# First layer's counted loop over extra blocks placed ahead of the fixed expert steps

**Trace summary.** One profiled execution on the slowest core, in us unless ns is written; L12 is line 12 of the kernel. 1 busy time (PEld: TensorE's weight loads), 2 busy tenths in 40 slices (PEclk: granted clock), 3 DMA queues, 4 the chain that ended last, 5 costly groups with the idle time before them and its releaser, 6 DMA issues.

```text
span 2227.5 us, 29410 instructions
## 1 busy us (share of the span) xinstructions
PE 1938.1 (87%) x11797; PEld 1049.0 (47%) x11798; DVE 837.9 (38%) x1748; ACT 393.9 (18%) x797; POOL 268.4 (12%) x246
## 2 busy tenths in 40 slices
PE   3987978999899998989896769877889999989894
PEld 1464763568644443434342337663664444434432
DVE  2454562438322222222221455453373233323234
ACT  0322323320111111111110014323221001001000
POOL 1120220013111111111111411110020000000000
PEclk9899998999999999999997879988999999999998
DMA  8215141865289999999974722111149999998971
GB/s 292 71 38 180 66 149 57 313 235 238 76 320 403 420 415 397 400 401 362 422 315 170 323 89 76 50 43 57 54 191 389 421 418 416 381 416 336 421 289 47
DMA packets 128655, 565.62 MB, mean 254 GB/s; under 512 B 18216, under 2 KB 51768, under 8 KB 77576
## 3 DMA queue, kind: packets, MB, share of 16 engines
q1 hardware_dynamic: 104624, 497.92, 56.6%
q0 software_dynamic: 18560, 64.19, 7.4%
q10 hardware_dynamic: 5336, 1.64, 0.3%
HBM read 550.48 MB, written 26.84 MB: 259 GB/s over the span
## 4 chain that ended last, share of the span: by engine, by line
PE 66%; DMA 14%; DVE 10%; issue 4%; POOL 2%; ACT 2%; ACTq 2%; SPq 1%; DVEq 0%; POOLq 0%
PE bank L798 62%; DMA U<-in_moe_w 5%; DVE U L1728 5%; DMA hT<-in_moe_w 2%; DMA EW<-in_moe_w 2%; ACT U L1451 2%; ACTq L1456 2%; PE bank L1262 1%; POOL rout L623 1%; PE bank L1072 1%; DMA U<-y_dram 1%; PE bank L1255 1%; DMA ring<-in_moe_w 1%; DMA U<-mod_dram 1%; DVE X L1788 0%
## 5 line engine op out<-in xcount | busy, mean ns | idle before, releaser
L798 PE MATMUL bank<-U 128*32 128x512 f32 (+9 forms) x5080 | 956.5, 404 | 81.4 <-DVE U L1728 23.6
L798 PEld LDWEIGHTS bank<-U 128*128 128x128 bf16 (+6 forms) x5080 | 427.0, 131 | 413.6 <-issue 321.4
L1451 ACT ACTIVATE U<-bank 128x512 f32<-128x512 f32 (+6 forms) x502 | 237.1, 498 | 1432.9 <-PE bank L798 1278.6
L798 PE MATMUL bank<-ring,U 128*32 128x512 f32 (+3 forms) x1720 | 436.0, 558 | 11.5 <-DMA hT<-in_moe_w 5.9
L798 PE MATMUL bank<-EW,U 128*32 128x512 f32 (+2 forms) x888 | 332.0, 618 | 18.2 <-DMA U<-in_moe_w 10.0
L2198 DVE SCALAR_TENSOR_TENSOR U<-bank,idxf,U 128x256 f32<-128x256 f32 x73 | 35.3, 484 | 568.1 <-ACT U L1451 568.1
L798 PEld LDWEIGHTS bank<-ring,U 128*32 128x32 f32 (+2 forms) x1720 | 170.2, 137 | 139.9 <-issue 123.4
L798 PE MATMUL bank<-hT,U 128*32 128x512 f32 (+2 forms) x576 | 198.3, 608 | 5.5 <-DMA U<-in_moe_w 2.8
L1728 DVE TENSOR_TENSOR U<-U,bank 128x512 f32<-128x512 f32 (+1 forms) x209 | 119.7, 575 | 206.8 <-PE bank L798 135.3
L798 PE MATMUL bank<-hT,ring 128*128 128x512 f32 (+2 forms) x416 | 177.2, 586 | 5.3 <-ACT hT L1451 3.3
L1728 DVE TENSOR_TENSOR U<-U 128x512 f32<-128x512 f32 (+4 forms) x191 | 162.5, 904 | 0.8
(11 more groups left out here) (205 smaller groups left out, 1319.5 us busy)
## 6 DMA issues: line engine op xcount, KB each, us to landing
U<-in_moe_w SPq DMA_DIRECT2D x150, 1024.0 KB, 15.1
ring<-in_moe_w SPq DMA_DIRECT2D x104, 1024.0 KB, 17.0
EW<-in_moe_w SPq DMA_DIRECT2D x78, 1024.0 KB, 14.1
hT<-in_moe_w SPq DMA_DIRECT2D x52, 1024.0 KB, 6.4
ring<-in_w_mod SPq DMA_DIRECT2D x48, 1024.0 KB, 7.1
ring<-in_w_in SPq DMA_DIRECT2D x22, 1024.0 KB, 7.4
ring<-in_w_out SPq DMA_DIRECT2D x8, 1024.0 KB, 6.3
U<-y_dram POOLq DMA_DIRECT2D x4, 2048.0 KB, 9.7
```

The lines of the kernel that those rows point to most:

```text
L798: return nc.tensor.matmul(o, lhsT, rhs, start=start, stop=stop)
L1451: return nc.scalar.activation(o, i, f, **kw)
```

**Timings so far.**

- median of 3 runs: 2224.77 us (2224.76 to 2228.23)
- the profiled execution's own time: 2229.45 us
- its span in the profile: 2227.5 us
- TensorE busy: 1938.1 us (87%)
- VectorE busy: 837.9 us (38%)
- ScalarE busy: 393.9 us (18%)
- GpSimd busy: 268.4 us (12%)
- DMA: 565.62 MB, mean 254 GB/s
- chain that ended last: TensorE 66%, DMA 14%, VectorE 10%, issue 4%

**Reference program.**

```python
def moe_ffn(h, router_w, router_bias, w1, w3, w2, sw1, sw3, sw2):
    scores = sigmoid(h @ router_w)                      # 64 experts
    _, top_idx = lax.top_k(scores + router_bias, 8)     # 8 experts for each token
    top_s = take_along_axis(scores, top_idx, axis=-1)
    top_w = 2.5 * top_s / sum(top_s)
    # the (token, expert) pairs are sorted by expert into padded blocks of 128 rows
    def expert_block(acc, blk):
        idx, wts, e = blk
        xb = h[idx]                                     # 128 rows of 1024
        hid = silu(xb @ w1[e]) * (xb @ w3[e])           # 256 columns
        out = (hid @ w2[e]) * wts[:, None]              # 1024 columns
        return acc.at[idx].add(out), None
    routed = lax.scan(expert_block, zeros, blocks)
    shared = (silu(h @ sw1) * (h @ sw3)) @ sw2
    return routed + shared
# layer: x = layer_norm(ALPHA * x + g_f * moe_ffn(modulate(x)))
```

**Modification.** The counted loop of the first layer moves from behind the fixed steps to between the shared expert and the first step, on all engines. It uses row, index and output buffer 2 in place of 0, and weight buffer 3 (the fourth), which gets the extra expert's weights first and the fifth expert of the list after the loop; the fourth expert of the list goes to weight buffer 4. The rows of the third step are gathered, and its one-hot matrix is made, behind the loop. The store of an extra block is waited for inside a turn, and counts as an eighteenth event of it. The four row vectors for the last normalisation are loaded behind the steps as before, now without the loop after them. Beside that, two pairs of semaphores are merged into one each (the landings of the first small inputs, and the two halves of the turned tokens). The second layer keeps its order.

```diff
--- before.py
+++ after.py
-EXTRA = (17, 18)
+EXTRA = (18, 18)
+XB = (2, 0)
+ORDER = ((0, 1, 2, 4, 3), (0, 1, 2, 3, 4))
+XSLOT = (3, 3)
...
 def slot_of(l, r):
-    return LOADS[l].index(r) % SLOTS
+    return ORDER[l][LOADS[l].index(r) % SLOTS]
 
 
 def times_loaded(l, r):
 
     n = LOADS[l].index(r)
-    return n // SLOTS + 1 + sum(-(-(len(LOADS[ll]) - n % SLOTS) // SLOTS) for ll in range(l))
+    return n // SLOTS + 1 + sum(slot_of(ll, e) == slot_of(l, r) for ll in range(l) for e in LOADS[ll])
...
+                def load_extra():
+
+                    sp.wait_ge(sem("xtable_ready"), l + 1)
+                    turns = sp.value_load(tabi[0:1, NE + NX:NE + NX + 1], min_val=1, max_val=NX)
+                    with sp.Fori(0, turns) as turn_no:
+                        r = sp.value_load(tabi[0:1, bass.ds(turn_no + NE, 1)], min_val=0, max_val=NE - 1)
+                        e = sp.value_load(tabi[0:1, bass.ds(r, 1)], min_val=0, max_val=NE - 1)
+
+                        sp.wait_ge(sem(f"extra{l}"), EXTRA[l] * turn_no + 1)
+                        load_up_of(XSLOT[l], e, f"extra_landed{l}")
+                        load_down_of(XSLOT[l], e, f"extra_landed{l}")
+                    return turns
...
                     elif n == 3:
                         sp.wait_ge(sem("shared_up_done"), TILES * l + len(tiles_of(l)))
-                    elif n == 4:
-                        sp.wait_ge(sem("shared_down_done"), TILES * l + len(tiles_of(l)))
                     if n == EARLY[l]:
                         sp.wait_ge(sem("table_ready"), l + 1)
+                    if n == 3 and l == 0:
+                        turns = load_extra()
+                    if b == 4 and n < SLOTS:
+                        sp.wait_ge(sem("shared_down_done"), TILES * l + len(tiles_of(l)))
                     e = r if n < EARLY[l] else sp.value_load(tabi[0:1, r:r + 1], min_val=0, max_val=NE - 1)
+                    if b == 3 and l == 0 and n < SLOTS:
+                        sp.wait_ge(sem(f"extra{l}"), EXTRA[l] * turns)
                     if n >= SLOTS:
 
...
-                sp.wait_ge(sem("down_done"), STEP0[l] + LAST[l][LOADS[l][len(LOADS[l]) - SLOTS]] + 1)
-                sp.wait_ge(sem("xtable_ready"), l + 1)
-                turns = sp.value_load(tabi[0:1, NE + NX:NE + NX + 1], min_val=1, max_val=NX)
-                with sp.Fori(0, turns) as turn_no:
-                    r = sp.value_load(tabi[0:1, bass.ds(turn_no + NE, 1)], min_val=0, max_val=NE - 1)
-                    e = sp.value_load(tabi[0:1, bass.ds(r, 1)], min_val=0, max_val=NE - 1)
-
-                    sp.wait_ge(sem(f"extra{l}"), EXTRA[l] * turn_no + 1)
-                    load_up_of(XSLOT, e, f"extra_landed{l}")
-                    load_down_of(XSLOT, e, f"extra_landed{l}")
+                if l == DEPTH - 1:
+                    sp.wait_ge(sem("down_done"), STEP0[l] + LAST[l][LOADS[l][len(LOADS[l]) - SLOTS]] + 1)
+                    load_extra()
                 if l < DEPTH - 1:
...
-                for i in range(NB):
-                    gather_step(i)
+                gather_step(0)
+                gather_step(1)
+
+                gp.wait_ge(sem("xtable_ready"), l + 1)
+                turns = gp.value_load(tabi[0:1, NE + NX:NE + NX + 1], min_val=1, max_val=NX)
+                with gp.Fori(0, turns) as turn_no:
+                    begun = EXTRA[l] * turn_no + 1
+
+                    gp.wait_ge(sem(f"extra{l}"), begun + 4)
+                    take_waits()
+                    gp.indirect_dma_start(out=XG[:, XB[l], :], out_offset=None, in_=h_dram[l][0:rows, :],
+                                          in_offset=bass.IndirectOffsetOnAxis(ap=idxi[:, XB[l], 0:1], axis=0),
+                                          bounds_check=rows - 1, oob_is_err=False,
+                                          compute_op=ALU.bypass).then_inc(sem("extra_gathered"), 16)
+
+                    gp.wait_ge(sem(f"extra{l}"), begun + AFTER_UP[l] + 8)
+                    take_waits()
+                    gp.indirect_dma_start(out=y_dram[l][0:rows * TOPK, :],
+                                          out_offset=bass.IndirectOffsetOnAxis(ap=sidx[:, XB[l], 0:1], axis=0),
+                                          in_=Y[XB[l]], in_offset=None,
+                                          bounds_check=rows * TOPK - 1, oob_is_err=False,
+                                          compute_op=ALU.bypass).then_inc(sem("extra_stored"), 16)
+                    gp.wait_ge(sem("extra_stored"), 16 * turn_no + 16)
+                    gp.sem_inc(sem(f"extra{l}"), 1)
+
+                gather_step(2)
                 for i in range(steps):
                     if i + NB < steps:
                         gather_step(i + NB)
                     scatter_step(i)
                 load_rows2()
-
-                gp.wait_ge(sem("xtable_ready"), l + 1)
-                turns = gp.value_load(tabi[0:1, NE + NX:NE + NX + 1], min_val=1, max_val=NX)
-                with gp.Fori(0, turns) as turn_no:
-                    begun = EXTRA[l] * turn_no + 1
...
                 extra_table()
                 slots(1)
                 shared_down(2)
-                slots(2)
                 shared_down(3)
                 pe.wait_ge(sem("sff_ready"), 2 * TILES * l + 2 * nt)
+                pe.wait_ge(sem("idx_ready"), first + 2)
                 pe.wait_ge(sem("xtable_ready"), l + 1)
+                turns = pe.value_load(tabi[0:1, NE + NX:NE + NX + 1], min_val=1, max_val=NX)
+                with pe.Fori(0, turns) as turn_no:
+                    begun = EXTRA[l] * turn_no + 1
+                    r = pe.value_load(tabi[0:1, bass.ds(turn_no + NE, 1)], min_val=0, max_val=NE - 1)
+
+                    pe.wait_ge(sem(f"extra{l}"), begun + 1)
+                    for x in range(nt):
+                        mm(bank[7][:, 0:7], PHS[l][:, XB[l], x, :], kvb[:, x, 0:7], x == 0, x == nt - 1)
+                    for x in range(nt):
+                        last = mm(bank[7][:, 7:12], PHS[l][:, XB[l], x, :], VAL[l][:, x, bass.ds(r, 1), :].rearrange("p e k -> p (e k)"), x == 0, x == nt - 1)
+                    last.then_inc(sem(f"extra{l}"), 1)
+
+                    pe.wait_ge(sem("extra_gathered"), 16 * turn_no + 16)
+                    turn_chunks(XG[:, XB[l], :], 0).then_inc(sem(f"extra{l}"), 1)
+
+                    pe.wait_ge(sem(f"extra{l}"), begun + AFTER_UP[l] - 1)
+                    pe.wait_ge(sem(f"extra_landed{l}"), 48 * turn_no + 48)
+                    for c in range(KC):
+                        last = mm(bank[2][:, :].rearrange("p (m n) -> p m n", m=2), XT[:, c * P:(c + 1) * P], W13[XSLOT[l]][:, :, c, :], c == 0, c == KC - 1)
+                    last.then_inc(sem(f"extra{l}"), 1)
+
+                    pe.wait_ge(sem(f"extra{l}"), begun + AFTER_UP[l] + 3)
+                    expert_turn(f"extra{l}")
+
+                    pe.wait_ge(sem(f"extra{l}"), begun + AFTER_UP[l] + 5)
+                    for y in range(2):
+                        for c in range(2):
+                            last = mm(bank[5 + y][:, :], HXT[:, c * P:(c + 1) * P], W2[XSLOT[l]][:, c, y * 512:(y + 1) * 512], c == 0, c == 1)
+                    last.then_inc(sem(f"extra{l}"), 1)
+
+                pe.wait_ge(sem(f"extra{l}"), EXTRA[l] * turns)
                 turn_rows(0)
+                slots(2)
                 up_step(0)
...
-                pe.wait_ge(sem(f"extra{l}"), EXTRA[l] * turns + 1)
+                pe.wait_ge(sem("y_ready"), 2 * (first + steps))
...
+                if l < DEPTH - 1:
+                    turns = extra_blocks()
                 xt_low(0)
...
+                        if i == XB[l]:
+                            act.wait_ge(sem(f"extra{l}"), EXTRA[l] * turns + 1)
                         y_low(i)
...
                 if l < DEPTH - 1:
-                    shared_hidden(3)
-                    hot(1)
                     indices(0)
                     extra_columns()
+                    hot(1)
+                    extra_rows()
+                    shared_hidden(3)
+                    indices(1)
+                    turns = extra_blocks()
                     hot(2)
-                    extra_rows()
-                    indices(1)
-                    hot(3)
-                    indices(2)
+
                     def hidden(i):
                         b = i % NB
                         dve.wait_ge(sem("sig_ready"), first + i + 1)
@@ -2217,9 +2285,13 @@
                         gated(i % NB, "gate_used", first + i + 1).then_inc(sem("hid_ready"), 1)
                         if i >= NB:
                             dve.wait_ge(sem(f"y_stored{b}"), 16 * (i // NB))
+                        elif i == XB[l]:
+                            dve.wait_ge(sem(f"extra{l}"), EXTRA[l] * turns + 1)
                         V_.tensor_copy(sidx[:, b, :], idxi[:, b, 1:2])
 
                     xt_high(0)
+                    indices(2)
+                    hot(3)
                     hidden(0)
```

(117 more changed lines are left out.)

15 lines of the change are left out of this document (5 added, 10 removed).

**Estimate beforehand.** The prediction took the loop to be bounded by latency alone, each stage waiting for the one before; 33 us lost at the front minus 32 us gained in the tail gave about 1 us more, 2226 us, range 2216 to 2234 us.

**Effect.** Change in run time: +0.25%.

| | before | after |
|---|---|---|
| median | 2223.15 us (10 runs) | 2227.93 us (10 runs) |
| ratio | | 1.0025, 95% interval 1.0013 to 1.0037 |
| the profiled execution's own time | 2229.45 us | 2227.01 us |
| its span | 2227.5 us | 2225.0 us |

The kernel became slower by a quarter of a per cent, by the ratio 5.6 us (2.9 to 8.2); the two medians are 4.8 us apart. So the spans are not to be compared; the stages are.

What follows compares the result with a forecast made beforehand.

Steps and rivals of the forecast that it cites:

- nothing covers the loop at the front, and the first step starts 33 us later: Between shared expert and first fixed step: the loop's stages still wait one for another; first step about 33 us later than 614.7.
- 30.8: Loop at the front: 30.8 us from the first matmul on the index tables to the last copy (1193.58 to 1224.38).
- The gather was not slower than in the tail: Extra block's gather at the front: it now meets weight loads, so plus 1 us was predicted.
- the third step's gather: Fixed steps: this gather starts only after the extra store and may come late, plus 1 us.
- The table reads: Ahead of the loop at the front: TensorE first reads the loop's table entries, some 1.2 us.
- 1 us won: Shared expert: a shorter path to the shared products gives 1 us back.
- the tail gains about 32 us: Layer's end: the loop's 34.4 us go, less an estimated 2 us for row loads beside scatter and read-back.
- the collision with the four row loads: Layer's end: last step's scatter and read-back share their queue with the four row vectors' loads, estimated at 2 us.
- the loop used to hide the row loads: Layer's end in the kernel before: the four row vectors' loads were taken to be hidden by the loop.
- the weight loads slide with the steps and absorb nothing: Fixed steps: weight loads are tied to the steps and slide with the first step's start, about 33 us later.
- no measurable change: Whole kernel: about 1 us more, 2226 us; chances same 0.47, faster 0.27, slower 0.26.

**Why the prediction came out as it did.**

The main cause of the measured outcome: the loop over extra blocks is a chain of single waits that nothing overlaps, at the layer's front as at its end, so moving it exchanges one bare stretch for another. At the end it held the layer for 34.4 us, and the move took that away. At the front it holds TensorE for 29.5 us more than before between the shared expert and the first fixed step. With one more (empty) turn of the loop the kernel took 29.6 us more with the loop at the front and 30.0 us more with it at the end, and the fixed steps behind it kept their 575 to 576 us. That exchange alone would win 4.9 us. More than that is lost elsewhere: 4.9 us in the tail, most of it because the read-back now meets the loads of four row vectors, 3.3 us in the shared expert, in which TensorE's granted clock was lower in this execution, and 1.0 us in the fixed steps. Together that leaves the changed kernel 4.2 us slower by the traces, of the 5.6 us measured.

**That nothing covers the loop at the front, and the first step starts 33 us later.** It started 32.7 us later, counted from the vector cast that follows the routing tables' matmuls. The sum was right by luck, as its terms missed both ways. From the first matmul on the tables to the last copy the loop took 27.5 us, not 30.8: the products ran at a higher granted clock, up 9.0 us at 0.79 against 10.1 at 0.70, down 3.7 us at 1.00 against 5.4 at 0.68, after a wait for the gather in which TensorE did nothing and its granted clock stood at 0.50 in both kernels. The gather was not slower than in the tail (6.8 us against 7.3), and the third step's gather held TensorE for 0.3 us rather than 1, inside the steps. The table reads took 1.9 us rather than 1.2. And in place of 1 us won, the shared expert took 3.3 us more; 27.5, 1.9 and 3.3 us are the 32.7 us. The following are the stretches of its second, third and fourth product in the changed kernel, eight matmuls each (stretch, length, busy time of TensorE's matmuls, its weight loads, VectorE, ScalarE and GpSimd, granted clock, DMA share, GB/s):

```profile
586.20:591.50 5.30, 5.30 (x13) 2.36 (x14) 3.47 (x16) 0.00 (x0) 1.15 (x1) 0.70 0.17 44
593.70:597.40 3.70, 3.70 (x8) 1.44 (x8) 1.11 (x4) 0.00 (x0) 1.02 (x1) 1.00 0.45 131
599.60:605.10 5.50, 5.40 (x8) 2.07 (x8) 0.00 (x0) 0.05 (x1) 0.00 (x0) 0.69 0.81 340
```

All four took 3.7 us in the profiled execution of before. The kernel before with its row loads moved had one of 5.4 us among four, the changed kernel with early row loads again two, at the same places. It is the clock, not more work: the mean granted clock is 1.00 in the short product (2.4 GHz throughout) and 0.70 and 0.69 in the long ones, so 1.2 GHz for a part of them. Over the whole shared expert TensorE was busy for 20.1 of 26.8 us here, at a granted clock of 0.87, and for 17.2 of 23.5 us before, at 1.00; it did the same work, with short gaps ahead of every product, in both. Whether the new order of the work brings the drops on stays open, but the old order has them too: besides the kernel before, three profiled executions have its front (row loads moved, merges alone, two turns at the end). Two of them had one long product among the four, and all three took 8.7 to 8.8 us for the fixed steps' first up product, which took 7.1 us in the kernel before and wherever the loop runs ahead of it. From the tables to the last fixed copy these three took 601.1 to 602.9 us, the kernel before 600.0 us, the kernel with the loop moved 633.7 us. So 1 to 3 us of what the front and the steps seem to lose is this scatter of the clock.

**That the tail gains about 32 us.** This is the step that missed: it gained 29.5 us (114.9 us from the last fixed step's copy to the second layer's first turned tile, 85.5 us after). The loop's 34.4 us went, but from the last copy to the first sum of the read-back it now took 16.8 us instead of 12.4, and 0.5 us went further on. The prediction gave the collision with the four row loads 2 us; the read-back's first load took 12.3 us from issue to first use, before 7.7 us. These loads write 2 MB (four rows of 4 KB, each to 128 partitions), and all DMA engines were busy in this stretch:

```profile
1218.00:1231.00 13.00, 0.39 (x1) 0.42 (x2) 0.00 (x0) 0.00 (x0) 4.28 (x9) 0.50 1.01 368
```

(Columns as above: 13 us at a DMA share of 1.01 and 368 GB/s. Before, the 8 us from the read-back's issue stood at 0.84 and 328 GB/s.) With the row loads of the changed kernel put under the last fixed steps, the tail got 3.0 us shorter, the read-back's first load came back to 7.8 us, and the kernel took 2224.66 us, 1.0013 of the kernel before (0.9997 to 1.0028).

**That the loop used to hide the row loads.** Wrong in kind too. With the row loads moved behind the loop in the kernel before, the loop's gather took 4.2 us instead of 7.3 (7.3 to 7.6 in three executions with the loads ahead of it). They had been on the path all along, and the prediction's price of the gather, 7.3 us from the trace of before, held them unseen. The Trainium skill, "DMA: Bandwidth & Descriptors", section "Issuing engines are not separate DMA queues", says that transfers started by any engine run on the same 16 DMA engines and interleave. The traces agree: the extra gather took 4.2 us alone, 6.8 us beside the weight loads that SyncE issued and 7.3 us behind the row loads that GpSimd issued itself.

**That the weight loads slide with the steps and absorb nothing.** Right. TensorE's waits for weights within the steps were 30.2 us before and 31.1 us after, the steps 574.6 and 575.5 us; three other executions with the old order took 575.5 to 575.7 us, and with a second turn of the loop ahead of them they took 575.8 us.

In all, the forecast was 1 us more, no measurable change; measured was 5.6 us more (2.9 to 8.2), 2227.93 us against the 2226 us named. That is small but clear of the noise, so "no measurable change" did not hold to the letter. The time named lies closer than the change does because it was reckoned from 2224.77 us, the median of three runs, and the ten runs gave 2223.15 us. The stages of the two traces give 4.2 us: the forecast's 1 us, plus 2.5 us missed in the tail, plus 1.0 us in the steps, less 0.3 us at the front. Against the kernel with the two semaphore merges alone (715.3 us over the same stages) it is 4.6 us. The remaining 1.0 to 1.4 us is within the interval, and no run here assigns it.

**What to carry to other kernels.**

A serial chain costs its own length wherever it stands alone on the path; moving it can pay where other work or another chain runs beside it at the new place, which no run here tried. Before pricing a move, look at what else was issued in the stretch that is vacated: loads that "were hidden" may have been stretching a transfer of that chain, and can stretch the next one on the path instead. And a delay ahead of a long stage that waits in part for loads need not be absorbed: here the loads are released by the stage's own steps, and 30 us of delay came out at its end as 30 us.

**What the runs showed of the hardware that was not expected.**

- The extra block's indirect gather (128 indices, of which 90 rows of 4 KB, 0.37 MB, were moved) took 4.2 us with nothing else in flight, 6.8 us beside 3 MB of weight loads and 7.3 to 7.6 us behind 2 MB of row loads. The gather of an empty block, which moved no rows, took 7.2 us beside 6 MB of weight loads, and 7.8 us beside 3 MB and the store of the turn before. So beside such loads its time does not come from its own bytes. The gathers of the fixed steps took 11.1 us at the median, under weight loads that keep the DMA engines 90% busy or more for most of the steps.
- Identical products of eight 128x512 float32 matmuls took 3.70 us or 5.3 to 5.4 us, at varying places from one execution to the next, in stretches where TensorE is busy about three quarters of the time (20.1 of 26.8 us with the loop moved, mean granted clock 0.87; 17.2 of 23.5 us before, at 1.00). A stage's time from one profile is uncertain by one or two such drops, 1.7 us each.
